# A two-layer mLSTM and pooling trunk on eight cores: first tiles by row slab, norm steps before state updates, chunks taken later

### Which function is being tuned?

```python
def step(carry, xs):
    C, n, m = carry
    ...
    num = (jnp.einsum('bhls,bshe->blhe', scores, vc)
           + jnp.einsum('blhd,bhde->blhe', qc, C) * w_inter...)
    den = jnp.sum(scores, axis=-1) + w_inter * jnp.einsum('blhd,bhd->bhl', qc, n)
    h = num / jnp.maximum(jnp.abs(den), jnp.exp(-m_t))
    C_new = carry_w * C + jnp.einsum('bhs,bshd,bshe->bhde', decay, kc, vc)
    ...
# mixer: hf = h * rsqrt(mean(h*h)) * head_g; out = (hf * sigmoid(o)) @ w_out
# trunk, in each of 2 layers, for the prompt and for the samples:
hp = hp + rmsnorm(mix_p, norm_mix_post[layer])
hp = hp + rmsnorm(sq_relu_mlp(rmsnorm(hp, norm_ffn_pre[layer]), w_up, w_down), norm_ffn_post[layer])
```

### Which lines change?

In stage C the seven first value tiles are built slab by slab as rows are ready, and the gate matmuls, which were built so before, run behind the row statistics. ScalarE no longer waits for the small tables first, weight block 1 is fetched after slab 10 and blocks 2 on after slab 13 (all after slab 8 before), and the gate and own-row steps move to later tiles. In stage D `row_dve` stands ahead of `update_dve` and `fin_dve`, and the transposes of head 3 are taken three steps later. At boundaries 0 and 2 each normalised chunk is taken five steps after its residual instead of two, and the first pre-norm sum three steps later.

```diff
         def xm_after(T):
-            return (T - 3) // 3 if T >= 3 and T % 3 == 0 and T <= 48 else None
+            first = (3, 6, 9)
+            if T in first:
+                return first.index(T)
+            return 3 + (T - 16) // 3 if T >= 16 and T % 3 == 1 and T <= 52 else None
...
-                    s += 3 + c % 4 if s < end and per == 16 else 2 + c % 4 // 2
+                    s += 3 + c % 4 if s < end and per == 16 else (5 if per == 8 else 2) + c % 4 // 2
...
-                tab[end + (2 if p == 16 else 0)] = [("rb", b, 0)]
+                tab[end + (2 if p == 16 else 3)] = [("rb", b, 0)]
...
-            if b >= 5 and b % 3 == 2 and b <= 29:
-                turn_pe(e, h, (b - 5) // 3)
+            d = 3 if h == 3 else 0
+            if b >= 5 + d and b % 3 == 2 and b <= 29 + d:
+                turn_pe(e, h, (b - 5 - d) // 3)
...
+            if b % 3 == 1 and 4 <= b <= 28:
+                row_dve(e, h, (b - 4) // 3)
             if i < 9 and b % 3 == 1:
                 update_dve(e, h, i)
...
-            if b % 3 == 1 and 4 <= b <= 28:
-                row_dve(e, h, (b - 4) // 3)
...
-            if b >= 6 and b % 3 == 0 and b <= 30:
-                turn_dve(e, h, (b - 6) // 3)
+            d = 3 if h == 3 else 0
+            if b >= 6 + d and b % 3 == 0 and b <= 30 + d:
+                turn_dve(e, h, (b - 6 - d) // 3)
...
@@ TensorE, stage C @@
-                for i, (c0, n) in enumerate(GRP["p"]):
-                    for half in range(2):
...
-                        ins = e.matmul(gb("p", i, half)[0:4, :n], lhsT=wg[:, kc, 4 * half:4 * half + 4], rhs=XPRE[:, kc, c0:c0 + n], ...)
+                if kc == 0:
+                    e.wait_ge(*at(("cw", 0)))
+                for t in range(7):
+                    if kc == 0:
+                        ring[0].take(("ct", t))
+                    ins = e.matmul(cbk(("ct", t))[:, 0:256], lhsT=XPRE[:, kc, 128 * t:128 * (t + 1)], rhs=WS[0]...[:, kc, :], ...)
...
+            for i, (c0, n) in enumerate(GRP["p"]):
+                for half in range(2):
+                    pt = ctake(e, ("gp", "p", i, half))
+                    for kc in range(16):
+                        ins = e.matmul(pt[0:4, :n], lhsT=wg[:, kc, 4 * half:4 * half + 4], rhs=XPRE[:, kc, c0:c0 + n], ...)
...
-            for T in range(96):
+            for T in range(7, 96):
...
-                if T == 11:
+                if T == 15:
                     e.wait_ge(*at("EEP"))
...
@@ ScalarE, stage C @@
-            e.wait_ge(*at("const"))
             e.wait_ge(*at("gpl"))
...
-                if T == 1:
+                for g in range(2 if T == 6 else 0):
...

+                if T == 9:
                     e.wait_ge(*at("LFp0"))
...
-                if T == 7:
+                if T == 13:
                     e.wait_ge(*at("NGEp"))
...
@@ GpSimd @@
-            e.wait_ge(*at(("xp", 8)))
-            for i in range(1, 12):
+            e.wait_ge(*at(("xp", 10)))
+            load_c(e, 1)
+            e.wait_ge(*at(("xp", 13)))
+            for i in range(2, 12):
                 load_c(e, i)
```

More of the change, by code:

```diff
@@ L1376, in pe @@
                 e.wait_ge(*at(("xp", kc)))
-                for i, (c0, n) in enumerate(GRP["p"]):
-                    for half in range(2):
[L1379 to L1383, removed]
+                if kc == 0:
[3 more added lines that the diff above has]
+                        ring[0].take(("ct", t))
+                    ins = e.matmul(cbk(("ct", t))[:, 0:256], lhsT=XPRE[:, kc, 128 * t:128 * (t + 1)], rhs=WS[0].rearrange("p (k c) -> p k c", k=16)[:, kc, :], start=(kc == 0), stop=(kc == 15))
+                    if kc == 15:
+                        ins.then_inc(S["pe"], tick("pe", ("ct", t)))
             e.wait_ge(*at("eps"))
@@ L1392, in pe @@
                 e.matmul(pt[0:4, :], lhsT=ones[:, 0:4], rhs=SSX[:, 512 * i:512 * i + 512], start=True, stop=True).then_inc(S["pe"], tick("pe", ("rwp", i)))
+            for i, (c0, n) in enumerate(GRP["p"]):
+                for half in range(2):
+                    pt = ctake(e, ("gp", "p", i, half))
+                    for kc in range(16):
+                        ins = e.matmul(pt[0:4, :n], lhsT=wg[:, kc, 4 * half:4 * half + 4], rhs=XPRE[:, kc, c0:c0 + n], start=(kc == 0), stop=(kc == 15))
+                    ins.then_inc(S["pe"], tick("pe", ("gp", "p", i, half)))
             e.wait_ge(*at("const"))
-            for T in range(96):
+            for T in range(7, 96):
                 i, t = T // 8, T % 8
@@ L1462, in act @@
                 e.activation(out=XPRE[:, c, :], in_=XST[c % 6], func=AF.Copy, scale=gpre[:, 0, c:c + 1]).then_inc(S["act"], tick("act", ("xp", c)))
[L1463 to L1468, removed]
+            e.wait_ge(*at("rtp"))
             e.activation(out=rst[:, 0:8], in_=cbk("rtp")[:, 0:8], func=AF.Ln, bias=epsc, scale=1.0 / D).then_inc(S["act"], tick("act", ("ev", "rtp")))
@@ L1475, in act @@
                 key = ("ct", T)
-                if T == 1:
+                for g in range(2 if T == 6 else 0):
+                    v = RSP[:, 512 * g:512 * g + 512]
+                    e.wait_ge(*at(("rwp", g)))
+                    e.activation(out=v, in_=cbk(("rwp", g))[0:4, :], func=AF.Ln, bias=epsc[0:4], scale=1.0 / D).then_inc(S["act"], tick("act", ("ev", ("rwp", g))))
+                    e.wait_ge(*at(("ev", ("rwp", g))))
+                    e.activation(out=v, in_=v, func=AF.Exp, scale=-0.5).then_inc(S["act"], tick("act", ("rsp", g)))
+                if T == 9:
                     e.wait_ge(*at("LFp0"))
```

### Where does the old version spend its time?

How to read it: one execution, slowest core, us unless ns; L and a number is a source line. 1 busy time by engine, 2 the same in 40 slices (tenths; PEclk the granted TensorE clock), 3 DMA queues, 4 the chain that set the end, 5 groups by cost and what they waited for, 6 DMA issues and landing times.

```text
span 3683.4 us, 57236 instructions; the slowest of 8 cores (3659.1 to 3683.4 us)
## 1 busy us (share of the span) xinstructions
PE 3306.1 (90%) x21030; PEld 2043.8 (55%) x21030; DVE 1326.4 (36%) x2489; ACT 933.0 (25%) x1850; POOL 362.0 (10%) x445
## 2 busy tenths in 40 slices
PE   4999888878588799999999996899699999999993
PEld 2877555555154455555555553555366666666662
DVE  3220334243434232332233254655223332332255
ACT  4534354443313411001100115133410011001111
POOL 0000101101103300000000005102400000000001
PEclk8999999998589899999999997999799999999997
DMA  6634364545436733333333329644853333333329
GB/s 166 148 59 87 93 170 117 144 126 150 143 75 140 161 69 69 68 63 65 69 69 69 66 47 203 142 94 84 191 92 69 69 69 68 66 66 68 68 47 206
DMA packets 122958, 371.64 MB, mean 101 GB/s; under 512 B 8876, under 2 KB 60336, under 8 KB 98224
## 3 DMA queue, kind: packets, MB, share of 16 engines
q0 software_dynamic: 53280, 237.39, 36.6%
q1 hardware_dynamic: 69408, 130.59, 10.8%
HBM read 492.40 MB, written 75.83 MB: 154 GB/s over the span
## 4 chain that ended last, share of the span: by engine, by line
PE 79%; DMA 7%; DVE 5%; issue 3%; ACT 3%; POOL 1%; SPq 0%; DVEq 0%; ACTq 0%; POOLq 0%
PE bank L419 27%; PE bank L404 25%; PE bank L855 6%; PE bank L389 6%; PE bank L1401 5%; DMA ACC<-hscr 4%; PE bank L872 4%; PE bank L436 2%; DMA ACC<-xinT 2%; PE bank L942 1%; DVE ACC L578 1%; POOL ACC L766 1%; ACT SCR L1048 1%; DVE ACC L1164 1%; DVE ACC L1121 1%
## 5 line engine op out<-in xcount | busy, mean ns | idle before, releaser
L404 PE MATMUL bank<-XNT,WB 128*128 128x384 bf16 (+1 forms) x4800 | 802.3, 330 | 43.5 <-DVE R L519 38.9
L419 PE MATMUL bank<-R,WB 128*128 128x384 bf16 (+1 forms) x4992 | 823.1, 327 | 8.6 <-ACT bank L680 7.2
L404 PEld LDWEIGHTS bank<-XNT,WB 128*128 128x128 bf16 x4800 | 473.2, 99 | 370.8 <-issue 60.6
L419 PEld LDWEIGHTS bank<-R,WB 128*128 128x128 bf16 x4992 | 488.5, 98 | 338.9 <-issue 11.5
L695 ACT ACTIVATE R<-R 128x384 bf16<-128x384 bf16 (+1 forms) x384 | 199.5, 524 | 1482.8 <-DVE R L519 1482.8
L529 DVE TENSOR_TENSOR ACC<-ACC,bank 128x384 f32<-128x384 f32 (+1 forms) x672 | 374.1, 557 | 454.0 <-PE bank L419 454.0
L519 DVE SCALAR_TENSOR_TENSOR R<-bank,ACC 128x384 bf16<-128x384 f32 (+1 forms) x384 | 214.2, 561 | 784.2 <-PE bank L404 726.7
L757 POOL DMA_DIRECT2D WB<-wst x143 | 77.2, 540 | 1887.6 <-PE bank L404 700.1
L855 PE MATMUL bank<-WB,XNT 128*128 128x256 bf16 (+1 forms) x2080 | 245.7, 276 | 2.9 <-DVE MISC L1608 1.5
L404 PE MATMUL bank<-XNT,MISC 128*128 128x384 bf16 (+1 forms) x1344 | 227.2, 330 | 22.4 <-DVE R L519 17.2
L855 PEld LDWEIGHTS bank<-WB,XNT 128*128 128x128 bf16 (+1 forms) x2080 | 199.7, 98 | 38.8 <-issue 7.5
(11 more groups left out here) (239 smaller groups left out, 2689.2 us busy)
## 6 DMA issues: line engine op xcount, KB each, us to landing
WB<-wst POOLq DMA_DIRECT2D x155, 1024.0 KB, 8.0
MISC<-wst POOLq DMA_DIRECT2D x35, 1024.0 KB, 8.0
ACC<-sc SPq DMA_DIRECT2D x64, 512.0 KB, 5.2
o_cs<-ACC SPq DMA_DIRECT2D x64, 512.0 KB, 3.5
ACC<-hscr POOLq DMA_DIRECT2D x28, 768.0 KB, 10.3
hscr<-ACC SPq DMA_DIRECT2D x20, 768.0 KB, 9.1
hscr<-ACC SPq DMA_DIRECT2D x16, 784.0 KB, 7.7
ACC<-xinT SPq DMA_DIRECT2D x16, 584.0 KB, 6.6
```

What stands on the lines that cost most here:

```text
L404: ins = e.matmul(pt[:, :n], lhsT=w[:, kc, 128 * (f % 2):128 * (f % 2) + 128], rhs=XNT[:, kc, cols], start=(kc == 0), stop=(kc == 15))
L419: ins = e.matmul(pt[:, :n], lhsT=w[:, kc, 128 * (c % 4):128 * (c % 4) + 128], rhs=HID[:, r % 2, kc, cols], start=(kc == 0), stop=(kc == 7))
```

### How long did it take before?

| | before |
|---|---|
| time, median of 3 | 3685.74 us |
| profiled execution, time | 3685.03 us |
| profiled execution, span of the slowest core | 3683.4 us |
| TensorE matmul busy | 3306.1 us, 90% |
| VectorE, ScalarE, GpSimd busy | 1326.4, 933.0, 362.0 us |
| chain that ended last | PE 79%, DMA 7%, DVE 5%, issue 3%, ACT 3% |
| matmul busy, 30 to 60 us / 60 to 90 us | 16.94 / 23.06 us |
| matmul busy, 900 to 1020 us | 65.26 us of 120 |

### What happened to the run time?

The edit saved 2.4% of the run time.

The changed kernel takes 3596.01 us against 3685.39 us: a ratio of 0.976, 95% interval 0.9741 to 0.9779. It is faster by 2.4%, or 89 us. Each time is the median of four executions, one of them slow; the ratio is of the fast ones alone. The profiled execution's slowest core spans 3592.4 us (3683.4 before). All eight cores now lie between 3589.5 and 3592.4 us, where they lay between 3659.1 and 3683.4.

A forecast was written before the change was run, and what follows sets the result against it. TensorE was taken to set the end, so its waits count: 10 us at the start, 35 in the state passes (24 and 11) and 18 at the boundaries sum to 63, so 3622 us, range 3588 to 3662.

The forecast's parts named there:

- The three woven passes, 24 us forecast: State passes of stage D: norm steps ahead of the state updates save 0.9 us in each of 27 chunks, 24 us.
- The last pass, 11 us forecast: Last state pass of stage D: the same norm-step move saves 1.2 us in each of nine chunks, 11 us.
- The boundaries, 18 us forecast: Two boundaries: chunks taken three steps later let statistics by on ScalarE, saving a third of TensorE's 56.1 us wait, 18 us.
- the forecast's slow side: Both boundaries: later chunks and later reciprocal make TensorE wait for its operands, 40 us each, giving 3705 us; slower, chance 0.04.
- The start, 10 us forecast: Start: dropping the small-tables wait and posting weights later lands ten megabytes near 52 us instead of 65, saving 10 us.
- the gate chain: Start: the chain from the gate matmuls has less time before it is needed, so only 10 us were counted saved.
- The likelier class, within 2%: Whole kernel: a time within 2% of the one before, chance 0.62, against 0.34 for faster by over 2%.

### Why was the prediction right in direction and short in size?

**The main cause.** The kernel is faster above all because the head-norm step no longer stands behind the state update on VectorE. Its product then starts as the update ends and not 1.41 us later, the one accumulator bank is free sooner in each chunk, and TensorE waits 1.05 us for it in the mean and not 2.23. With that move alone the three woven passes took 580.0 us against 619.8, all of what the whole change gained there, and the last pass 118.5 against 124.1: 45 of the 89 us. When the norm step stayed early and two idle VectorE operations put the product off by 0.95 us, 22.8 us came back as cost, and TensorE's wait for that bank rose by 20.6 us on one core. So it is the product's time that counts, and not that ScalarE is released early, but for some 3 us.

**The three woven passes, 24 us forecast, 39.8 measured: the term that failed.** The place and the mechanism were right, the size was not. The forecast took the product to start 2.15 us after the first state update, of which the two updates take about 1.5, and so counted 0.65 us of norm work, 0.9 us a chunk with the waits between engines. But the row of the chain of waits that it read was the second update of the pair. The timeline has the pair ending at 758.96 us and the product starting at 760.37, so the gap is 1.41 us. A chain names only the piece that something waited for; the pair has to be read in the timeline. That 27 times 1.41 is 38 us is close to the 39.8 partly by luck. On one core with every record TensorE's wait for the bank fell by 28.2 us (53.5 to 25.3), near the 24 forecast. Two more terms were missing from the sum: 3.3 us of waits for ScalarE's scaled states, and 8.3 us of busy time, as the same matmuls ran at a granted clock of 0.98 in place of 0.97.

**The last pass, 11 us forecast, 7.7 measured.** The norm step's move alone gave 5.6. 1.2 us in each of nine chunks was too much: the head of that pass has two row banks, and no wait of TensorE for the rows' bank (L908) stands there even before. The wait that fell is one of the transposes of that head (L956), which the profile puts down to a small VectorE copy (L1134): 20.0 us before and 12.1 with the move alone, on core 1. The rest of the change adds 2.1 us; the later turns of head 3 are the likely reason, which no run shows by itself.

**The boundaries, 18 us forecast, 25.0 measured.** The mechanism held: around boundary 0 ScalarE stood 52.6 us in 110 at residual transfers with the post-norm statistic queued behind them, and 26.4 after. VectorE stood 22.3 us for that statistic and TensorE 17.17 us for VectorE; after, TensorE's wait there is 7.21. Delaying the chunks alone gave 23.5 us at the two boundaries. The forecast's third of the 56.1 us that TensorE waited for VectorE was a guess. Of that wait 42.1 us went away, but 25.2 came back as waits for the normalised chunks themselves (9.8 to 35.0). That was the mechanism of the forecast's slow side, at a fraction of its 40 us a boundary. (Twice 40 on the forecast's 3622 makes 3702 and not the 3705 it names.) The higher clock at the boundary (0.81 to 0.88) stands on the other side. The Trainium skill, in "PSUM — Partial Sum Buffer", section "Engine vs sequencer instructions", says that the queues of ScalarE, VectorE and GpSimd are strictly first in, first out; the trace agrees, with the 22.3 us that VectorE stood for a statistic behind ScalarE's transfers.

**The start, 10 us forecast, 13.0 measured.** The forecast had the last rows land near 52 us; the last slab's matmuls start at 47.74 us, after 67.80 before. With only the weight blocks posted later the first product of stage D came 9.2 us earlier, with all of the stage's edits 12.3. The forecast kept its number low for a wrong reason. It feared the gate chain, and no wait of TensorE for it shows; the one new stall in the tiles, 3.99 us, is at a bank held by the carried-state copy behind a moved own-row step.

**The sum.** 63 us were forecast and 89 measured; 3596.01 us lies inside 3588 to 3662. The likelier class, within 2%, missed by the size of the pass term: with 40 us there in place of 24 the sum is 79 us, or 2.1%. Of the last 10 us the boundaries make 7 and the start 3, the last pass takes 3 back, and most of the rest is the slowest core, which came nearer to the others.

The Trainium skill, in "Perfetto Trace Analysis", section "Matmuls", advises that independent matmul groups rotate through different banks so that one's evacuation overlaps the next's work. This kernel's heads 0 to 2 put every chunk's rows in one bank, and the trace agrees with the advice: TensorE waited 53.5 us for that bank's reader before and still 25.3 after on the same core, and none of these waits falls in head 3, whose rows use two banks. That is no proof, as no products of a next head are woven between head 3's chunks; a second bank for heads 0 to 2 was not tried.

### What carries over to other kernels?

Where one bank is handed from chunk to chunk, look for what its reader has in front of it in its own queue: small steps that only feed another engine belong ahead of the large ones. What can be gained is the gap between the large work's end and the reader's start: here 1.41 us in a chunk, of which TensorE's wait gave back 1.18 in the mean. An operation that waits for a transfer should be put in its engine's queue as late as its user allows, since all that stands behind it waits too. When steps are moved to later tiles, check what other work is hung on their count, here a copy behind step 8 that held a bank for 4 us.

### What did the runs show of the hardware?

At boundary 2 the transfers took twice as long and the kernel still gained there. The accumulating ones had a median of 10.3 us between issue and landing before, 20.3 after and 21.3 with the chunks later alone, but 10.5 with stage C alone changed (all on core 1). With the chunks later they are posted closer together: the first eight within 39 us (2468.45 to 2507.20), and within 62 before (2546.96 to 2609.21). The boundary's stretch became 12.9 us shorter all the same.

With less waiting the granted clock was a little higher. In eight chunk periods of a woven pass (core 1, 398.8 to 483.2 us before, 384.7 to 457.2 after) it was 0.98 and 1.00, and 549 and 550 matmuls were busy for 65.65 and 63.77 us.

The cores drew together, from 24.3 us between the fastest and the slowest in the profiled executions to 2.9; with stage C alone changed they lay between 3661.0 and 3668.3 us. Why they do was not tested.
